# The value products of two attentions, split by output partitions into two products of 64 stationary columns

## What was changed

Each value product is issued as two: the first 64 columns of the stored values against the two heads that belong to partitions 0 to 63 of the output, and the same columns against the two heads that belong to partitions 64 to 127. The waits, the transposes, the copies and the places of the results stay as they were; the halves of PSUM that nobody read are no longer written.

```diff
+            def heads_apart(v, par):
+                return v.rearrange("p (u r t) -> p r u t", u=2, r=2)[:, par, :, :]
+
             def ds_values(n, g, c, t0, keys, parts):
...
                 for kc, (k0, KC, v) in enumerate(parts):
-                    mm = pe.matmul(ps[:, 7, :], v, at_pt[0:KC, kc, :, :].rearrange("p h t -> p (h t)"),
-                                   start=(kc == 0), stop=(kc == len(parts) - 1))
+                    for par in range(2):
+                        mm = pe.matmul(heads_apart(ps[HD * par:HD * par + HD, 7, :], par), v[:, 0:HD],
+                                       at_pt[0:KC, kc, par:4:2, :], start=(kc == 0), stop=(kc == len(parts) - 1))
                 mm.then_inc(S["ds_o_ready"], 1)
...
                     for i, (v, pt) in enumerate(of_keys):
-                        mm = pe.matmul(ps[:, 7, :], v, pt.rearrange("p q t -> p (q t)"),
-                                       start=(i == 0), stop=(i == len(of_keys) - 1))
+                        for par in range(2):
+                            mm = pe.matmul(ps[HD * par:HD * par + HD, 7, par * SEQ:(par + 1) * SEQ], v[:, 0:HD],
+                                           pt[:, 2 * par:2 * par + 2, :].rearrange("p q t -> p (q t)"),
+                                           start=(i == 0), stop=(i == len(of_keys) - 1))
                     mm.then_inc(S["ns_o_ready"], 1)
```

## The computation

```python
# first block's attention: 16 heads of 64, 4 groups of keys and values
logits = jnp.einsum("bqgrd,bqkgd->bqgrk", qg, kg) * scale
p = jax.nn.softmax(jnp.where(valid, logits, -jnp.inf), axis=-1)
o = jnp.einsum("bqgrk,bqkgd->bqgrd", p, vg)
...
# second block's attention: three branches, gated and summed
o_cmp = jnp.einsum('bghqc,bcgd->bqghd', p1, vc)
o_slc = jnp.einsum('bghqnl,bgqnld->bqghd', p2, vg)
o_win = jnp.einsum('bghqr,brgd->bqghd', p3, vwc)
o = gates[..., 0:1] * o_cmp + gates[..., 1:2] * o_slc + gates[..., 2:3] * o_win
```

## The kernel as it stood

| | before |
|---|---|
| median of 3 runs | 2061.96 us (2059.77 to 2067.17) |
| span of the profiled execution | 2058.7 us |
| TensorE (PE) busy | 1992.0 us, 97% |
| weight loads (PEld) busy | 1881.0 us, 91% |
| VectorE (DVE) busy | 1071.6 us, 52% |
| ScalarE (ACT) busy | 922.9 us, 45% |
| GpSimd (POOL) busy | 1282.6 us, 62% |
| the low part of eight tiles on POOL (L2091) | 524 times, 2462 ns each |
| granted TensorE clock | 9 tenths or more in all 40 slices |

### Profiler output for the unedited kernel

The page is one execution under the profiler, slowest core; times in us unless marked ns, Lnnn a source line. Parts: engine busy times, 40 slices in busy tenths (PEclk is TensorE's granted clock), DMA queues, the critical chain, the costliest instruction groups (busy, mean ns, idle before and its releaser), DMA issues.

```text
span 2058.7 us, 44027 instructions
## 1 busy us (share of the span) xinstructions
PE 1992.0 (97%) x17516; PEld 1881.0 (91%) x17516; DVE 1071.6 (52%) x1648; ACT 922.9 (45%) x1618; POOL 1282.6 (62%) x528
## 2 busy tenths in 40 slices
PE   8999998999999999999998999999999999999998
PEld 8999787888799999999985999999998887899998
DVE  5781677566578725781375677111173245334431
ACT  5433553111243344343456543444446555556553
POOL 6888362000277887888640688877657655677886
PEclk9999999999999999999999999999999999999999
DMA  7445332000145454445420355554354333354552
GB/s 286 163 174 188 129 111 75 3 2 3 49 157 178 169 184 164 166 181 184 144 103 1 144 184 183 198 191 149 140 192 177 134 124 110 126 185 144 183 189 98
DMA packets 40985, 291.46 MB, mean 142 GB/s; under 512 B 4496, under 2 KB 5776, under 8 KB 5904
## 3 DMA queue, kind: packets, MB, share of 16 engines
q1 hardware_dynamic: 40560, 288.26, 39.2%
q10 hardware_dynamic: 288, 1.18, 0.2%
HBM read 288.38 MB, written 1.05 MB: 141 GB/s over the span
## 4 chain that ended last, share of the span: by engine, by line
PE 31%; issue 27%; POOLq 20%; POOL 19%; ACT 1%; DVE 1%; DMA 0%; DVEq 0%; SPq 0%; ACTq 0%
POOLq L2095 19%; POOL w_low L2091 19%; PE ps L635 9%; PE ps L643 9%; PE ps L639 9%; PE ps L1458 2%; PE ps L1446 1%; PE ps L1436 1%; POOLq L2090 0%; DMA X<-x_in 0%; ACT units L1997 0%; POOLq L2107 0%; ACT units L1528 0%; DVE units L2117 0%; ACT w_high L1528 0%
## 5 line engine op out<-in xcount | busy, mean ns | idle before, releaser
L2091 POOL TENSOR_TENSOR w_low<-wring,w_high 128x1024 fp32r<-128x1024 f32 x524 | 1282.3, 2462 | 759.6 <-ACT w_high L1528 729.7
L635 PE MATMUL ps<-in_high,w_high 128*128 128x256 f32 (+1 forms) x2808 | 810.0, 288 | 12.7 <-POOL w_low L2091 4.3
L643 PE MATMUL ps<-in_high,w_low 128*128 128x256 f32 (+1 forms) x2808 | 801.4, 285 | 0.0
L639 PE MATMUL ps<-in_low,w_high 128*128 128x256 f32 (+1 forms) x2808 | 799.6, 285 | 0.0
L1528 ACT ACTIVATE w_high<-wring 128x1024 fp32r<-128x1024 f32 x524 | 542.6, 1055 | 258.7 <-PE ps L635 253.3
L635 PEld LDWEIGHTS ps<-in_high,w_high 128*128 128x128 f32 x2808 | 530.9, 189 | 25.8 <-issue 15.9
L643 PEld LDWEIGHTS ps<-in_high,w_low 128*128 128x128 f32 x2808 | 531.2, 189 | 0.0
L639 PEld LDWEIGHTS ps<-in_low,w_high 128*128 128x128 f32 x2808 | 530.1, 189 | 0.4
L635 PE MATMUL ps<-hid_high,w_high 128*128 128x272 f32 (+1 forms) x880 | 250.6, 285 | 0.0
L643 PE MATMUL ps<-hid_high,w_low 128*128 128x272 f32 (+1 forms) x880 | 250.5, 285 | 0.0
L639 PE MATMUL ps<-hid_low,w_high 128*128 128x272 f32 (+1 forms) x880 | 250.0, 284 | 0.0
(11 more groups left out here) (353 smaller groups left out, 2625.6 us busy)
## 6 DMA issues: line engine op xcount, KB each, us to landing
wring<-stream SPq DMA_DIRECT2D x270, 1024.0 KB, 4.8
con<-consts SPq DMA_DIRECT2D x1, 2199.0 KB, 16.6
X<-x_in SPq DMA_DIRECT2D x1, 1088.0 KB, 8.1
units<-decay ACTq DMA_DIRECT2D x1, 1024.0 KB, 4.9
out<-AL SPq DMA_DIRECT2D x4, 256.0 KB, 2.2
AL<-stream SPq DMA_DIRECT2D x2, 256.0 KB, 19.9
par<-params SPq DMA_DIRECT2D x1, 187.0 KB, 6.0
con<-consts ACTq DMA_DIRECT2D x1, 130.0 KB, 5.3
```

The costliest lines, as they stand in the source:

```text
L635: mm = pe.matmul(o, wh, high(k), start=(k == 0), stop=False)
L639: mm = pe.matmul(o, wh, low(k), start=False, stop=False)
L643: mm = pe.matmul(o, wl, high(k), start=False, stop=(k == kt - 1))
L2091: pool.tensor_tensor(w_low[:, (half + h) % SPLIT_RING, :], wring[:, slot, h * HALF * P:(h + 1) * HALF * P], w_high[:, (half + h) % SPLIT_R ...
```

## A guess before measuring

The prediction took TensorE to bound both attentions. Its saving of 22.2 us, less 3.4, 3 and 1.5, left about 14 us, so it forecast 2047 us, between 2040 and 2056 us.

## On the chip

Change in run time: -1.1%.

| | before | after |
|---|---|---|
| median time | 2061.96 us (2059.77 to 2067.17, 5 runs) | 2041.8 us (2038.59 to 2043.01, 5 runs) |
| span of the profiled execution | 2058.7 us | 2041.0 us |
| PE busy | 1992.0 us | 1972.0 us |
| PEld busy | 1881.0 us | 1877.6 us |
| POOL busy | 1282.6 us | 1283.6 us |

After to before is 0.9894 (95% interval 0.9876 to 0.9913): 20.2 us are gone. TensorE is busy 20.0 us less and its weight loads 3.4 us less; the busy time of the other engines moves by 1 us at most. The time is inside the predicted range, 1.8 us from its fast end, and one of the five runs (2038.59 us) is beyond it.

What follows compares the result with a forecast made beforehand.

Steps and rivals of the forecast that it cites:

- The overlap, read ahead of the result: Value products of both attentions: two halves on different output partitions cost about 0.43 us together, saving 0.43 us for each of 52.
- The strongest rival: Value products: full-height halves streaming 256 float32 columns don't overlap, loads and switches are added, about 2067 us; chance of slower 0.05.
- It lies on the path: Both attentions: TensorE bounds them, hardly idling beside the second, so TensorE time given back there shortens the span.
- The first two subtractions: Both attentions: 3.4 us for starts of runs and 3 us for entering and leaving half columns, off the 22.2 us.
- The first, 3.4 us: Each of the 16 runs of products starts with one half alone, 0.21 us, together 3.4 us.
- The second, 3 us: Entering and leaving half columns, about 0.15 us each, 32 times: 4.8 us at most, perhaps 3 beyond existing changes.
- The third subtraction: First attention: ScalarE and VectorE have little slack in a step, so 1 to 2 of 8.5 us unseen, taken as 1.5.

## Review

### Why the prediction was right

**The main cause.** The time fell because two value products of 64 stationary columns that write different halves of the partitions run on TensorE at the same time. A product of 512 float32 columns held TensorE for 0.86 us; the pair that replaces it holds it for 0.43. A run of five products went from 4.68 to 2.46 us, and over 52 products that is 22.4 us of TensorE time (the forecast put 22.2), of which 20.2 us were measured (2061.96 to 2041.8 us). With the same half products issued so that neighbours write the same partitions, the run took 4.89 us and the kernel 2076.8 us. So it is neither the smaller weight load nor the smaller output, but the neighbour. That the neighbour also has the same stationary columns is not what pays, as far as the traces show, though no run separates it: both products of a pair load them anyway, and 64-column pairs with different stationary columns overlap elsewhere in the kernel.

**The overlap, read ahead of the result, held.** The prediction took it from 64-column pairs of 128 columns in the RWKV mixer, whose records stood 0.05 to 0.07 us apart where one after the other they would take 0.107. For 256 columns the measured halving is complete. The Trainium skill, page "TensorEngine Tiling (Array Packing)", section "Tiling Modes", lists 128x64 as two tiles and says under "Key Properties" that different tiles can load weights and multiply in parallel. The 0.43 us for a pair agree. The strongest rival, that full-height half products of 256 float32 columns would not overlap and the kernel take about 2067 us, was wrong for this order. It came true only when all products of one half were issued before those of the other, and then by 14.2 us (2076.8 against 2062.6 us of the kernel before in the same series), not by its 5 us.

**It lies on the path.** In the second attention TensorE alternates between the attention and weight products and hardly idles (busy 271.7 of 280.5 us before), so what is taken from its column time comes off the span. From the first logits to the last projection 14.7 us went, for 32 products worth 13.8; the clock there was 0.99, after 0.98 before, which may be the rest. With half products in the second attention alone the kernel took 13.8 us less and this stretch 14.6 us less; with half products in the first alone the kernel took 6.0 us less.

**The first two subtractions were too large.** They took 6.4 us off, and about 0.8 us show. This is why 14 us were forecast and 20.2 measured, almost half as much again; the range held it with 1.8 us to spare. The first, 3.4 us, assumed that each run of products starts with one half alone. It does not: the run of five takes 2.46 us, and at 0.43 to 0.44 us for each pair that leaves about 0.3 us for the changes of rows and columns and nothing for a lone half of 0.21 us. The second, 3 us for entering and leaving the half columns, was mis-sized: what it costs in the first attention is about 0.1 us in each run, 0.8 us for its eight, since the ten records of filling products that follow the values grew from 1.28 to 1.38 us. In the second attention nothing is missing at all: the run of five gained 2.22 us where five times 0.43 is 2.15. Page "TensorEngine Tiling (Array Packing)", section "Key Properties", of the Trainium skill says that a change of tiling mode drains TensorE. The trace is in line with it: behind the logits the first product of a run holds TensorE longer than the next one in both kernels, 0.96 against 0.86 us before and 0.48 against 0.43 after. What the change adds to such gaps is 0.1 us in a run at most.

**The third subtraction was too small and wrong in its cause.** It put 1.5 us of the first attention's 8.5 down to slack that ScalarE and VectorE lack; in the profiled executions 5.8 us arrived there (65.8 to 60.0 us), so 2.7 are missing. In the first steps, 0.75 us of the 0.86 arrive (6.08 to 5.33 us a step), and the missing 0.1 is in TensorE's own filling products, not in another engine. What is missing beyond that is mostly the granted clock: it was 0.82 over the last four steps and 0.73 in two of them, partly at 1.2 GHz, and the twelve records of a step's values took 2.55 and 2.19 us where they take 1.66 us at 2.4 GHz. With the clock at 1.00 there, in a kernel with filling products in the last waits, the steps were 4.7 to 5.1 us apart instead of 6.4, so ScalarE and VectorE do allow the shorter step. The clock differs from one execution to the next in this stretch: with the whole products of before in the first attention, it took 65.8 us at 0.92 in one execution and 68.6 us at 0.88 in another. Whether the shorter products make TensorE fall to the half clock more often, or it was this execution alone, stays open.

### What to carry to other kernels

Where a product computes both halves of its output partitions and only one half of each is used, split it into two of 64 stationary columns, each with the moving columns that belong to its half, and issue the two next to each other. The order is what pays: alternating halves took 2.46 us for a run of five, the same products one half after the other 4.89 us. Before such a change, look in the trace for products of that form that are already there: the distance of their starts against the time of their columns says whether they overlap.

### What the runs showed that was not expected

- The order of the same half products was worth 35 us in time (2041.8 against 2076.8 us), more than the 22.4 us of column time. In the second attention the stretch grew from 265.8 to 283.5 us, and in the first from 60.0 to 75.9 us, with the granted clock at 0.83 instead of 0.88. Why the clock was lowest there stays open.
- A run of half products, all of one side and then all of the other, was slower than the whole products it replaces: 4.89 against 4.68 us. It passes from 128 rows to 15 rows once for each side.
- The half clock comes and goes between executions. With the same instructions on TensorE in the first attention, in two kernels that differ only in the second, the last steps were 4.95, 5.15 and 6.07 us apart in one, and 4.96, 6.39 and 6.42 us in another.
